# Feed-forward weights stored once per layer as bfloat16 in DRAM, in a two-layer mixer network

**Profile.** The page is one execution under the profiler, slowest core; times in us unless marked ns, Lnnn a source line. Parts: engine busy times, 40 slices in busy tenths (PEclk is TensorE's granted clock), DMA queues, the critical chain, the costliest instruction groups (busy, mean ns, idle before and its releaser), DMA issues.

```text
span 1895.2 us, 31801 instructions; the slowest of 8 cores (1855.0 to 1895.2 us)
## 1 busy us (share of the span) xinstructions
PE 1635.8 (86%) x10399; PEld 789.7 (42%) x10584; DVE 813.6 (43%) x1635; ACT 831.3 (44%) x1685; POOL 455.1 (24%) x825
## 2 busy tenths in 40 slices
PE   4767989998899888988889779998899997899896
PEld 2334434443444334444334333444344443454343
DVE  4644542456314653135553345344561355403422
ACT  3343345353553445534344434544355443564311
POOL 2431441132301332013141133112240131301110
PEclk9768999999899999999899989998999999999998
DMA  9815957898658988489958895878956779546996
GB/s 185 164 56 113 206 100 168 154 206 159 146 99 153 179 161 183 90 162 206 164 106 175 163 200 96 176 142 167 193 102 153 148 148 224 100 79 127 201 155 128
DMA packets 89712, 286.21 MB, mean 151 GB/s; under 512 B 14000, under 2 KB 18864, under 8 KB 89552
## 3 DMA queue, kind: packets, MB, share of 16 engines
q0 software_dynamic: 58928, 193.16, 62.5%
q1 hardware_dynamic: 30048, 90.95, 14.4%
q10 hardware_dynamic: 576, 0.06, 0.0%
HBM read 430.42 MB, written 33.55 MB: 245 GB/s over the span
## 4 chain that ended last, share of the span: by engine, by line
PE 61%; DMA 16%; DVE 8%; issue 7%; ACT 6%; POOL 2%; DVEq 0%; ACTq 0%; POOLq 0%
PE ps L941 18%; PE ps L926 16%; DMA ws<-ffn_w 14%; PE ps L900 6%; PE ps L693 4%; PE ps L713 3%; PE ps L845 3%; PE ps L865 3%; PE ps L843 2%; ACT PT L1094 2%; PE ps L791 2%; PE ps L847 1%; DVE ps L1579 1%; DVE RG L1504 1%; DVE yb L1580 1%
## 5 line engine op out<-in xcount | busy, mean ns | idle before, releaser
L926 PE MATMUL ps<-hT,ws 128*128 128x512 bf16 x1979 | 491.7, 397 | 61.4 <-DMA ws<-ffn_w 49.8
L941 PE MATMUL ps<-ws,fT 128*128 128x512 bf16 x1960 | 484.6, 382 | 24.3 <-DMA ws<-ffn_w 19.9
L653 POOL DMA_DIRECT2D ws<-ffn_w x256 | 141.3, 552 | 1048.2 <-PE ps L941 597.2
L1094 ACT ACTIVATE PT<-ps 128x512 bf16<-128x512 f32 (+3 forms) x544 | 253.7, 493 | 207.1 <-PE ps L865 157.8
L1571 DVE TENSOR_TENSOR fT<-yb 128x512 bf16<-128x512 f32 x256 | 186.6, 735 | 318.4 <-ACT yb L1136 317.4
L926 PEld LDWEIGHTS ps<-hT,ws 128*128 128x128 bf16 x2048 | 196.1, 101 | 302.5 <-issue 105.3
L1136 ACT ACTIVATE yb<-ps 128x512 f32<-128x512 f32 x256 | 152.6, 596 | 297.5 <-PE ps L926 283.9
L941 PEld LDWEIGHTS ps<-ws,fT 128*128 128x128 bf16 x2048 | 187.9, 98 | 214.8 <-issue 27.0
L865 PE MATMUL ps<-vaug,PT 128*128 128x65 bf16 x1648 | 140.4, 197 | 23.9 <-DVE RG L1504 23.6
L865 PEld LDWEIGHTS ps<-vaug,PT 128*128 128x128 bf16 x1648 | 105.0, 100 | 67.8 <-issue 31.9
L713 PE MATMUL ps<-hT,wm 128*128 128x512 bf16 x489 | 115.6, 380 | 4.9 <-ACT gth L1002 2.3
(11 more groups left out here) (229 smaller groups left out, 1941.5 us busy)
## 6 DMA issues: line engine op xcount, KB each, us to landing
ws<-ffn_w POOLq DMA_DIRECT2D x256, 512.0 KB, 7.6
xm<-x SPq DMA_DIRECT2D x32, 512.0 KB, 8.7
wm<-w_out POOLq DMA_DIRECT2D x32, 512.0 KB, 18.5
x_d<-xm SPq DMA_DIRECT2D x32, 512.0 KB, 6.8
xf<-x_d SPq DMA_DIRECT2D x32, 512.0 KB, 16.8
xm<-x_d SPq DMA_DIRECT2D x32, 512.0 KB, 11.3
wm<-w_feat POOLq DMA_DIRECT2D x28, 512.0 KB, 9.7
x_d<-xf SPq DMA_DIRECT2D x16, 512.0 KB, 9.3
```

What stands on the lines that cost most here:

```text
L653: dma(out=ws[:, n % NWS, :], in_=src).then_inc(*ws_in[n % NWS].inc(v, k))
L926: t = T.matmul(ps[:, 4 + n % 4, :], lhsT=w, rhs=hT2[:, c, :], start=(c == 0), stop=(c == 7))
L941: t = T.matmul(ps[:, 4 + ti, :], lhsT=fT[:, s8 * 4 + c, ti * 128:(ti + 1) * 128], rhs=ws[:, slot, c * 512:(c + 1) * 512], start=(s8 == 0 a ...
L1094: A.activation(out=PT[:, N % NPT, 0:ncol], in_=ps[:, n % 2, 0:ncol], func=AF.Exp, scale=SCALE).then_inc(*act_p.inc(N))
```

**Starting point.**

- median of 3 runs: 1894.96 us
- the profiled execution: 1896.44 us, span 1895.2 us (cores 1855.0 to 1895.2)
- TensorE matmuls busy: 1635.8 us, 86%
- VectorE, ScalarE, GpSimd busy: 43%, 44%, 24%
- mean granted TensorE clock of the slowest core: 0.946
- chain that ended last: PE 61%, DMA 16% (ws from ffn_w 14%)
- HBM: 430.42 MB read, 33.55 MB written
- ws loads: 256 of 512 KB, median 7.6 us from issue to landing

**Reference program.**

```python
for l in range(2):
    h = rms_norm(x, pre_mix_norm[l])
    z = h @ w_in[l]                                  # 1024 -> 1932
    ...
    mix = concatenate([y_conv, y_pool, y_sgu, y_nsa], axis=-1)
    x = x + rms_norm(mix @ w_out[l], post_mix_norm[l])
    h = rms_norm(x, pre_ffn_norm[l])
    f = square(relu(h @ ffn_w1[l]))                  # 1024 -> 4096
    x = x + rms_norm(f @ ffn_w2[l], post_ffn_norm[l])
```

**Patch.** An internal DRAM tensor `wb_d` takes the feed-forward weights of both layers in bfloat16. GpSimd issues 64 DRAM to DRAM transfers that convert one piece each (1 MB read, 512 KB written), spread evenly over the attention score steps of units 0 to 3: 8 in unit 0 and 24 in unit 1 for layer 0, 16 each in units 2 and 3 for layer 1. The feed-forward part of unit 0 still loads its 32 pieces from float32; those of units 1 to 7 load 224 pieces from `wb_d`, each behind a wait for its group of 8 conversions. GpSimd still issues all of them. On SyncE the load of `bc` for layer 1 moves from unit 3's projections to its `sel` step.

```diff
+    wb_d = nc.dram_tensor("wb_d", [L, 32, 128, 2048], BF16, kind="Internal").ap()
...
+        wb_in = [dma_signal(f"wb_in{n}") for n in range(8)]
...
+        def ffn_weights(l, k):
+            return P["ffn_w1"][l, k] if k < 16 else P["ffn_w2"][l, k - 16]
+        CONVERT = [(0, 0, 0), (1, 0, 8), (1, 0, 16), (1, 0, 24), (2, 1, 0), (2, 1, 8), (3, 1, 16), (3, 1, 24)]
...
-                    if u == NG - 1:
-                        yield mt(u, "feat", 4)
-                        q.wait_ge(*dve_vtok.at(NG - 1, 3))
-                        dma(out=bc[:].rearrange("p a c -> p (a c)"), in_=P["sgu_ln"][1].partition_broadcast(128)).then_inc(*bc_in.inc(1))
                     if u < NU - 1:
                         yield mt(u, "cq", 0)
                         for i in range(4):
                             load_x(u + 1, i, "n1")
+                    if u == NG - 1:
+                        yield mt(u, "sel", 0, 6)
+                        q.wait_ge(*dve_vtok.at(NG - 1, 3))
+                        dma(out=bc[:].rearrange("p a c -> p (a c)"), in_=P["sgu_ln"][1].partition_broadcast(128)).then_inc(*bc_in.inc(1))
...
-                        src = P["ffn_w1"][v // NG, k] if k < 16 else P["ffn_w2"][v // NG, k - 16]
+                        if v:
+                            q.wait_ge(*wb_in[4 * (v // NG) + k // 8].at("all"))
+                            src = wb_d[v // NG, k]
+                        else:
+                            src = ffn_weights(0, k)
                         dma(out=ws[:, n % NWS, :], in_=src).then_inc(*ws_in[n % NWS].inc(v, k))
-            merged(mixer(), feed())
+            def convert():
+                for u, l, k0 in CONVERT:
+                    nth = [c for c in CONVERT if c[0] == u].index((u, l, k0))
+                    many = sum(c[0] == u for c in CONVERT)
+                    for k in range(k0, k0 + 8):
+                        a, b = mt(u, "s", 0), mt(u, "s", len(STEPS[u % NG]) + LAG - 1)
+                        yield a + (b - a) * (8 * nth + k - k0) / (8 * many)
+                        dma(out=wb_d[l, k], in_=ffn_weights(l, k)).then_inc(*wb_in[4 * l + k // 8].inc("all"))
+
+            merged(mixer(), feed(), convert())
```

**Outcome.** Run time went up by 4.1%.

The kernel became slower: 1973.3 us in the median, against 1895.2 us before in the same comparison. The ratio is 1.0408 with a 95% interval of 1.0379 to 1.0436. One execution fell into a slower state of the chip, in which the cores of one die show a lower granted clock, and took 2075.3 us; such executions count in no ratio here, and the four others took 1967.8 to 1976.7 us. The profiled execution of after has a span of 1966.7 us, before 1895.2 us.

A forecast was written before the change was run, and what follows sets the result against it. Where the change acts, TensorE was taken to set the pace, held up by feed-forward weights. Terms of 48 + 10 - 35 - 3 = 20 us gained gave 1875 us, range 1838 to 1915.

The forecast's parts named there:

- The step, 58 us in all: Loads of units 1 to 7 in bfloat16: fewer TensorE waits for feed-forward weights, 48 us, and some clock back, 10 us.
- most waits for feed-forward weights after unit 1 go: Feed-forward lines of TensorE: 60 of 69.7 us of waits lie there, 80% removed, 48 us gained.
- some clock comes back: Busy stretches: clock of 0.96 rises towards the 0.99 of the best, counted as 10 us gained.
- the term for unit 1: Unit 1's scores: 24 conversions, about 77 us of transfer, delay its float32 weights; TensorE loses about 35 us.
- the term of 3 us for the other units: Units 0, 2 and 3: conversions fall where the queue has room or nearly so, 3 us lost.
- 3.2 us of all 16 engines: Price of each of the 64 conversions, taken from float32 loads by the same bytes read.
- The strongest way to the other side: A conversion takes twice 3.2 us, units 1 and 2 starve for 77 and 25 us, about 1940 us; slower 0.31.

**Why the prediction was wrong.**

The main cause: the conversions cost 135 us, and the loads that they make possible give back 57. With all 64 conversions left out and the loads kept in bfloat16 the kernel took 1837.8 us; with the conversions 1973.3; before the change 1895.2.

- **The gain was forecast well.** The step, 58 us in all, was that most waits for feed-forward weights after unit 1 go, 48 us, and that some clock comes back, 10 us. Without conversions the kernel gained 57 us, the waits for weights fell from 69.7 to 23.5 us, and in the change itself the time from unit 4 to the end fell from 1066 to 1005 us.

- **The cost was forecast at 38 us and was 135.** That is the step that failed, and by it the sign: the term for unit 1 (35 us, measured 83) and the term of 3 us for the other units (measured about 50 in units 2 and 3).

- **A conversion was priced too low.** I took 3.2 us of all 16 engines, from the float32 loads, "by the same bytes read", and left out that it also writes DRAM. (A piece has 0.524 MB and not 0.512; with that the rows give the 3.2 and 1.6 us that I used.) By the software queue's time in the runs with and without conversions it takes 4.2 us, by the DMA time of units 1 to 3 4.4 to 4.6 us; why the two counts differ is not shown. Transfers that only store the 512 KB took 1.7 us, and those that read and write half of it 1.9 us. That the DRAM write makes the difference to 3.2 us fits these numbers, but no run separates it from the fuller queue. The Trainium skill (HBM Reference, Specifications) gives about 358 GB/s for each core when both cores of a pair stream. As an estimate from that page, the 1.57 MB that a conversion reads and writes would take 4.4 us, if reads and writes count together, which it does not say. The measured 4.2 to 4.6 us agree; by the same figure half a conversion would take 2.2 us and a store 1.5, so the agreement is a rough one. No run here had one core of a pair idle, so whether DRAM or the engines set this rate stays open.

- **Unit 1 was mis-sized most, 35 us against 83** (291 us with the conversions, 208 without). I set 77 us of transfers against 67 us of scores and let about half of them be absorbed there. My own rows left less room: the free 0.34 of 67 us is 23 us, so 54 us of transfers would have remained (and the score matmuls of the trace take 61 us, 262.9 to 323.6). The 24 conversions added 111 us of DMA time to a unit that has 208 - 154 = 54 us free over its whole length. So 57 of the 83 us could not fit at these prices, and the other 26 us of the loss are DMA time that stayed unused elsewhere in the unit (a share of 0.91 over 291 us). The DMA share stayed near 1 for 147 us, well beyond the scores, a weight piece landed 53.8 us after its issue there, and TensorE was busy for half of that time. The granted clock fell with it, from 0.98 to 0.85 over the unit (the matmuls' own time in it went from 191 to 205 us).

- **Units 0, 2 and 3 were said to have room, 3 us.** Units 2 and 3 lost 28 and 22 us against the run without conversions. At 4.2 us, 16 conversions are 67 us of transfers into score stages that lasted 77 and 87 us before and have their weights to load as well. Up to the start of unit 1 the time is 14 us longer on the slowest cores and 10 us longer than without conversions in the median of the eight; a wait of 4.8 to 12.5 us there is for residual rows of x, and it is 2.7 us when the conversions go in 4 KB packets.

- **The strongest way to the other side named the right course, with the wrong condition:** a conversion at twice 3.2 us that starves units 1 and 2 for 77 and 25 us, 1940 us, with a chance of 0.31 for slower. They lost 83 and 28 us, though a conversion took only 1.3 to 1.4 times 3.2 us. The stretches had less free time than I had counted, so the dearer price was not needed; that the two losses came so near is luck.

- **Rivals that fell.** With conversions in 4 KB packets instead of 32 KB the kernel took 1975.3 us: the packets are not the cause. With half of each piece converted, in as many transfers and the same order, it took 1881.8 us, so the hold-up is not a fixed one per transfer or per issue; half the bytes cost 34 to 44 us of the 135, as when only the excess over the free time is paid. With the conversions spread over whole units it took 1943.9 us: unit 1 stayed full (a DMA share of 0.96), so bunching inside a unit explains only 29 us. Not tested is the order in the queue: the weight pieces stand behind conversions that GpSimd issued before them.

**What to carry to other kernels.**

Price a DRAM to DRAM transfer by what it reads and writes, and set it against the free DMA time of the very unit that has to carry it, at the rates that transfers show when the queue is full. That the total falls is not enough: here the software queue's time went from 1184 to 1086 us, but the work moved from units that had room after the change into the few in front, above all the one whose own loads were not yet made smaller. A preparation that pays back later wants to stand where the DMA is idle, or to be made thin enough that the loads behind it still arrive within the lead that their buffers give.

**What the runs showed that had not been expected.**

A mean DMA share below 1 over a unit does not mean that the unit has room. With the conversions spread evenly by plan, units 2 and 3 ran at 0.83 and 0.79 and lost 22 and 15 us against the run that loads bfloat16 without converting (0.59 and 0.58). In unit 2 the first 120 us ran at 1.01 and the second at 0.66, and TensorE's waits for weights lay in the first. The loss is not in proportion to the bytes, and not the same everywhere: in unit 2 half of each conversion cost nothing and the whole 28 us, in unit 3 9 and 22 us. And a full software queue slows the other queue as well: loads of x from SyncE went from 8.7 to 17.2 us to landing. With conversions in 4 KB packets instead of 32 KB the rows of x came earlier in unit 0 (TensorE waited 2.7 us for them on every core, 4.8 to 12.5 with large packets), at the same total time.
